# Trunk with two expert layers: routing work moved inside the shared expert, the last rows' modulation inputs and the last scatter split

## What was changed

- The gate row products of the second norm stand ahead of the conditioning products, and the copy of the gate stands between the two norms of ScalarE. Table loads of ScalarE are called for ahead by an operation on an unused tile.
- Second norm: half of the eight modulations goes to VectorE. In layer 0 the conditioning products are spread around the transposes and the router. In layer 1 four of the eight now stand between the last scatter of layer 0 and the first transposes ("the last rows" of `ada_w`, group 2), and their weights are loaded ahead of those of `w_grp` and `w_out`.
- Shared expert: the positions, the count of blocks and the list are computed between its parts. The second split of x moves behind the count; the shared hidden values come after `block_list`.
- The last scatter of each layer multiplies all of `yh` first, then `yl`, and releases the residual of the first 128 rows halfway. The final rows are scaled and stored in halves of 512 columns.

```diff
@@ -90 @@
         stat = sb("stat", [P, 4])
+        unused = sb("unused", [P, 1])
         scl = sb("scl", [P, 2, KD])
@@ -233 @@
         stored = sem("stored")
+        half_scattered = sem("half_scattered")
@@ -285 @@
                       + [(("shared", 0, i), NSLOT + i) for i in range(3)])
-        odd_units = (list(zip(sect(1, "low", "high"), (6, 7, 9, 10))) + [(("grp", 1, 0), 8)]
-                     + list(zip([("out", 1, i) for i in range(4)], (11, 0, 1, 3)))
-                     + list(zip(ada(1, 2), (4, 2, 5, 6, 7, 9, 10, 8)))
+        odd_units = (list(zip(sect(1, "low", "high"), (6, 7, 9, 10)))
+                     + list(zip(ada(1, 2, range(4)), (11, 0, 1, 3))) + [(("grp", 1, 0), 8)]
+                     + list(zip([("out", 1, i) for i in range(4)], (4, 2, 5, 14)))
+                     + list(zip(ada(1, 2, range(4, KD)), (6, 7, 9, 10)))
                      + [(("shared", 1, i), NSLOT + i) for i in range(3)])
@@ -437 @@
                                      ).then_inc(more_landed[l][3 * j + n], 16)
-            sp.wait_ge(stored, 16 * TC)
+            sp.wait_ge(stored, 16 * 2 * TC)
@@ -509 @@
-            def square_sums(n):
+            def load_table(func):
+                nc.scalar.activation(unused[:], eps[:, 0:1], func)
+            def square_sums(n, between=lambda: None):
+                load_table(ACT.Sqrt)
                 if n == 0:
@@ -521 @@
                                          ).then_inc(rms_ready, 1)
+                    if c == 0:
+                        between()
@@ -635 @@
             def moe(l):
-                square_sums(2 * l + 1)
-                modulate(2 * l + 1)
-                copy_gate(l, 1)
+                square_sums(2 * l + 1, lambda: copy_gate(l, 1))
+                load_table(ACT.Sigmoid)
+                modulate(2 * l + 1, range(4))
                 act.wait_ge(halves_filled, l + 1)
...
                 act.wait_ge(shared_filled, l + 1)
-                nc.scalar.activation(shs, PS[:, 4, :], ACT.Silu).then_inc(shared_silu, 1)
+                nc.scalar.activation(shs, PS[:, 5, :], ACT.Silu).then_inc(shared_silu, 1)
                 f = main[l]
@@ -690 @@
             square_sums(4)
-            for c in range(TC):
-                act.wait_ge(out_ready, c + 1)
-                act.dma_start(out_d[c * P:(c + 1) * P, :], x[:, c, :]).then_inc(stored, 16)
+            for n in range(2 * TC):
+                c, h = n // 2, n % 2
+                act.wait_ge(out_ready, n + 1)
+                act.dma_start(out_d[c * P:(c + 1) * P, h * 512:(h + 1) * 512], x[:, c, h * 512:(h + 1) * 512]
+                              ).then_inc(stored, 16)
@@ -710 @@
                     else:
-                        V.scalar_tensor_tensor(out=x[:, c, :], in0=x[:, c, :], scalar=stat[:, c:c + 1],
-                                               in1=gates[:, 0, :], op0=ALU.mult, op1=ALU.mult).then_inc(out_ready, 1)
+                        for h in range(2):
+                            cols = slice(h * 512, (h + 1) * 512)
+                            V.scalar_tensor_tensor(out=x[:, c, cols], in0=x[:, c, cols], scalar=stat[:, c:c + 1],
+                                                   in1=gates[:, 0, cols], op0=ALU.mult, op1=ALU.mult
+                                                   ).then_inc(out_ready, 1)
@@ -721 @@
-            def split_x(l):
-                for c in range(TC):
+            def split_x(l, cs):
+                for c in cs:
                     src = x[:, c, :].rearrange("p (q k) -> p k q", k=KD)
...
                                                  in1=xh[:, c, :, :].bitcast(F32), op0=ALU.mult, op1=ALU.subtract)
-                ins.then_inc(split_ready, 1)
+                    ins.then_inc(split_ready, 1)
@@ -760 @@
-            def residual(l, which):
+            def residual(l, which, ready=None):
...
                         dve.wait_ge(out_filled, 4 * l + 2 * c + 2)
+                    else:
+                        ready(c)
                     own.step(V.tensor_tensor(xn[:, c, :].rearrange("p (b n) -> p b n", b=2), PS[:, 2 * c:2 * c + 2, :],
@@ -773 @@
-                split_x(l)
+                split_x(l, range(1))
                 if l == 0:
@@ -823 @@
+                if l == 0:
+                    take_row(1, 1)
                 dve.wait_ge(sel_ready, l + 1)
@@ -837 @@
+            def place_tokens(l):
@@ -846 @@
+            tokens, blocks, last = (need[0:E, NMORE + i:NMORE + i + 1] for i in range(3))
+            def count_blocks(l):
+                own.step(V.tensor_copy(tokens, PS[0:E, 6, HB + P:HB + P + 1]))
+                own.wait()
+                own.step(V.tensor_scalar(need[0:E, 0:NMORE], blkno[0:E, :], tokens, None, ALU.is_lt))
+                own.wait()
+                V.tensor_reduce(blocks, need[0:E, 0:NMORE], AX_X, ALU.add).then_inc(count_ready, 1)
+            def rank_blocks(l):
+                dve.wait_ge(cum_filled, l + 1)
+                own.step(V.tensor_copy(last, PS[0:E, 2, 0:1]))
+                own.wait()
+                V.tensor_scalar(over[0:E, :], slotno[0:E, :], last, None, ALU.is_ge).then_inc(over_ready, 1)
...
-                tokens, blocks, last = (need[0:E, NMORE + i:NMORE + i + 1] for i in range(3))
-                own.step(V.tensor_copy(tokens, PS[0:E, 6, HB + P:HB + P + 1]))
-                own.wait()
-                own.step(V.tensor_scalar(need[0:E, 0:NMORE], blkno[0:E, :], tokens, None, ALU.is_lt))
-                own.wait()
-                V.tensor_reduce(blocks, need[0:E, 0:NMORE], AX_X, ALU.add).then_inc(count_ready, 1)
-                dve.wait_ge(cum_filled, l + 1)
-                own.step(V.tensor_copy(last, PS[0:E, 4, 0:1]))
-                own.wait()
-                V.tensor_scalar(over[0:E, :], slotno[0:E, :], last, None, ALU.is_ge).then_inc(over_ready, 1)
                 dve.wait_ge(list_filled, l + 1)
-                own.step(V.tensor_copy(ctl[0:1, TAB_E:TAB_E + LIST], PS[0:1, 4, 8:8 + LIST]))
-                own.step(V.tensor_scalar(ctl[0:1, TAB_A:TAB_A + LIST], PS[0:1, 4, 8:8 + LIST], E - 1.0, None, ALU.min))
-                own.step(V.scalar_tensor_tensor(out=over[0:1, :], in0=PS[0:1, 4, 8 + LIST:8 + 2 * LIST], scalar=-1.0,
+                own.step(V.tensor_copy(ctl[0:1, TAB_E:TAB_E + LIST], PS[0:1, 3, 8:8 + LIST]))
+                own.step(V.tensor_scalar(ctl[0:1, TAB_A:TAB_A + LIST], PS[0:1, 3, 8:8 + LIST], E - 1.0, None, ALU.min))
+                own.step(V.scalar_tensor_tensor(out=over[0:1, :], in0=PS[0:1, 3, 8 + LIST:8 + 2 * LIST], scalar=-1.0,
                                                 in1=slotno[0:1, :], op0=ALU.mult, op1=ALU.add))
-                own.step(V.tensor_scalar(ctlf[0:1, 1:1 + TRIPS], PS[0:1, 4, 8:8 + LIST:TRIO], E - 0.5, None,
+                own.step(V.tensor_scalar(ctlf[0:1, 1:1 + TRIPS], PS[0:1, 3, 8:8 + LIST:TRIO], E - 0.5, None,
                                          ALU.is_lt))
@@ -941 @@
                 scale_x(2 * l + 1, range(1))
-                take_row(1, 1 + l)
+                if l == 1:
+                    take_row(1, 2)
                 scale_x(2 * l + 1, range(1, TC))
...
                     params(1, 1)
+                modulate(2 * l + 1, range(4, KD))
                 route(l)
+                place_tokens(l)
+                count_blocks(l)
+                split_x(l, range(1, TC))
+                rank_blocks(l)
                 for n in range(2):
...
                     one_hot(n, n).then_inc(f.hot_ready, 1)
-                dve.wait_ge(shared_silu, l + 1)
-                V.tensor_tensor(shid.rearrange("p m t -> p (m t)"), PS[:, 5, :], shs, ALU.mult
-                                ).then_inc(shared_hidden, 1)
                 for n in range(2, 4):
...
                 block_list(l)
+                dve.wait_ge(shared_silu, l + 1)
+                V.tensor_tensor(shid.rearrange("p m t -> p (m t)"), PS[:, 4, :], shs, ALU.mult
+                                ).then_inc(shared_hidden, 1)
@@ -986 @@
                     y_low(f, i + PAIRS)
-                dve.wait_ge(f.scattered, trips + PAIRS)
                 dve.wait_ge(f.gather_taken, trips * 2 + (2 * PAIRS + 1))
-                residual(l, 1)
+                residual(l, 1, lambda c: dve.wait_ge(half_scattered, l + 1) if c == 0
+                         else dve.wait_ge(f.scattered, trips + PAIRS))
@@ -1313 @@
                 n = 2 * l + 1
+                pe.wait_ge(gate_ready, 2 * l + 1)
+                gate_rows(l, 1)
                 if l == 0:
                     pe.wait_ge(params_ready, 3)
-                    ada_units(1, 1)
-                    transposes(n)
+                    ada_units(1, 1, range(3))
+                    transposes(n, range(1))
+                    ada_units(1, 1, range(3, 4))
+                    transposes(n, range(1, TC))
+                    ada_units(1, 1, range(4, 6))
                 else:
-                    ada_units(1, 2)
+                    ada_units(1, 2, range(4, KD))
```

(77 more changed lines are left out.)

## What the kernel has to compute

```python
def route(xf, w_router, bias):
    scores = jax.nn.sigmoid(xf @ w_router)
    biased = scores + bias
    grp_score = lax.top_k(biased.reshape(N, 8, 8), 2)[0].sum(-1)
    _, gidx = lax.top_k(grp_score, 4)                 # 4 of 8 groups
    ...
    _, idx = lax.top_k(jnp.where(emask, biased, -jnp.inf), 8)
    wts = jnp.take_along_axis(scores, idx, axis=1)
    return idx, wts / wts.sum(-1, keepdims=True) * 2.5

def moe_ffn(h, ...):                                  # 64 experts of width 256, one shared
    shared = (jax.nn.silu(xf @ s1) * (xf @ s3)) @ s2
    routed = sum over chosen e of wts[e] * ((silu(xf @ w1[e]) * (xf @ w3[e])) @ w2[e])
    return shared + routed

def reference(x, c, ...):
    cond = jax.nn.silu(c)
    for l in range(2):
        sh1, sc1, g1, sh2, sc2, g2 = split(cond @ ada_w[l] + ada_b[l], 6)
        h = rmsnorm(x, norm1_g[l]) * (1 + sc1) + sh1
        x = x + g1 * (even_mixer(h, ...) if l == 0 else odd_mixer(h, ...))
        h = rmsnorm(x, norm2_g[l]) * (1 + sc2) + sh2
        x = x + g2 * moe_ffn(h, ...)
    return rmsnorm(x, final_g)
```

## Where the time went without the edit

| | |
|---|---|
| median of 3 runs | 1378.79 us (1378.69 to 1382.99) |
| profiled execution, its own time | 1384.06 us |
| its span | 1382.3 us |
| PE, PEld busy | 95%, 49% |
| DVE, ACT busy | 27%, 25% |
| chain that ended last | PE 89%, DVE 6%, ACT 2%, DMA 2% |
| pair loop, one pair of experts | 15.17 us, 6 loads of 1 MB |
| DMA | 506.21 MB, mean 366 GB/s, 405 to 422 GB/s in most slices of the loops |

### One profiled run, no edit

The page is one execution under the profiler, slowest core; times in us unless marked ns, Lnnn a source line. Parts: engine busy times, 40 slices in busy tenths (PEclk is TensorE's granted clock), DMA queues, the critical chain, the costliest instruction groups (busy, mean ns, idle before and its releaser), DMA issues.

```text
span 1382.3 us, 17469 instructions
## 1 busy us (share of the span) xinstructions
PE 1318.6 (95%) x6548; PEld 679.9 (49%) x6548; DVE 379.5 (27%) x1157; ACT 351.0 (25%) x623; POOL 7.3 (1%) x31
## 2 busy tenths in 40 slices
PE   4998999999999999999997999999999999999996
PEld 1865445444544454454445746445444544544443
DVE  1395152222212222222214334222122222222123
ACT  2035131222222222222212212222222222222223
POOL 1000000000000000000000000000000000000000
PEclk9999989999999999999998998999999999999998
DMA  9997663999999999999997564699999999999992
GB/s 368 396 419 297 265 251 153 411 417 406 422 416 415 418 405 421 418 416 407 415 415 302 197 242 185 285 412 411 417 415 422 414 410 416 412 417 421 412 417 88
DMA packets 79800, 506.21 MB, mean 366 GB/s; under 512 B 8072, under 2 KB 9224, under 8 KB 23440
## 3 DMA queue, kind: packets, MB, share of 16 engines
q1 hardware_dynamic: 78880, 504.13, 89.1%
q10 hardware_dynamic: 880, 1.52, 0.3%
HBM read 504.57 MB, written 1.05 MB: 366 GB/s over the span
## 4 chain that ended last, share of the span: by engine, by line
PE 89%; DVE 6%; ACT 2%; DMA 2%; issue 0%; SPq 0%; DVEq 0%; ACTq 0%
PE PS L1221 32%; PE PS L1253 17%; PE PS L1204 10%; PE PS L1264 9%; PE PS L1191 4%; PE PS L1170 4%; DVE gates L1014 3%; PE PS L1348 2%; PE PS L1238 2%; DMA ring<-in_ada_w 2%; PE PS L1134 2%; PE PS L1378 1%; PE PS L1230 1%; PE PS L1297 1%; ACT hT L530 1%; PE PS L1277 1%
## 5 line engine op out<-in xcount | busy, mean ns | idle before, releaser
L1253 PE MATMUL PS<-ring,hidT 128*64 128x512 f32 x1024 | 233.8, 598 | 2.1 <-DVE hidT L923 2.1
L1221 PE MATMUL PS<-ring,xn 128*64 128x512 f32 x1024 | 226.8, 595 | 0.0
L1221 PE MATMUL PS<-ring,xg 128*64 128x512 f32 x1024 | 226.8, 595 | 0.0
L1204 PE MATMUL PS<-hot,xh 128*128 128x256 f32 x512 | 142.3, 311 | 6.3 <-DVE hot L880 4.7
L1221 PEld LDWEIGHTS PS<-ring,xn 128*64 128x64 f32 x1024 | 70.7, 137 | 130.3 <-issue 127.9
L1221 PEld LDWEIGHTS PS<-ring,xg 128*64 128x64 f32 x1024 | 70.7, 137 | 130.2 <-issue 127.9
L1204 PE MATMUL PS<-hot,xl 128*128 128x256 f32 x512 | 127.9, 282 | 0.0
L1253 PEld LDWEIGHTS PS<-ring,hidT 128*64 128x64 f32 x1024 | 67.8, 136 | 120.5 <-issue 109.6
L1204 PEld LDWEIGHTS PS<-hot,xh 128*128 128x128 f32 x512 | 98.1, 192 | 57.3 <-issue 49.2
L624 ACT ACTIVATE hid<-PS 128x256 f32<-128x256 f32 (+1 forms) x66 | 25.3, 384 | 344.5 <-PE PS L1221 333.5
L1264 PE MATMUL PS<-yh,hotT 128*128 128x512 f32 x264 | 105.2, 398 | 1.2 <-DVE yl L937 1.2
(11 more groups left out here) (208 smaller groups left out, 987.0 us busy)
## 6 DMA issues: line engine op xcount, KB each, us to landing
ring<-in_moe_w SPq DMA_DIRECT2D x402, 1024.0 KB, 10.3
ring<-in_ada_w SPq DMA_DIRECT2D x48, 1024.0 KB, 13.7
ring<-in_ev_w_in SPq DMA_DIRECT2D x10, 1024.0 KB, 15.6
ring<-in_sh_w SPq DMA_DIRECT2D x6, 1024.0 KB, 11.0
ring<-in_ev_w_out SPq DMA_DIRECT2D x4, 1024.0 KB, 11.8
ring<-in_od_w_in SPq DMA_DIRECT2D x4, 1024.0 KB, 17.6
ring<-in_od_w_out SPq DMA_DIRECT2D x4, 1024.0 KB, 14.3
x<-in_x SPq DMA_DIRECT2D x1, 1024.0 KB, 5.5
```

Source lines behind the costliest of these rows:

```text
L1204: ins = M(PS[:, 7, o:o + GW], half[:, c, k, :], hot[:, gp, c, :], start=(n == 0), stop=(n == 3))
L1221: ins = M(PS[rows, 6, :], xg[gp][:, k, tokens], w13[:, :, k, :], start=(k == 0), stop=(k == KD - 1))
L1253: ins = M(PS[rows, 4 + h, :], hidT[:, j, rows], slot_view(slots[2][0], 2)[:, j, h * 512:(h + 1) * 512], start=(j == 0), stop=(j == 1))
```

## Expected

TensorE was taken to bound the kernel, nearly all in the unchanged pair loop; removed waits of 1 + 3.3 + 4.1 + 4.2 + 2.2 = 14.8 us plus 2 us of clock gave 1362 us, range 1355 to 1368.

## Measured

Run time went down by 1.3%.

| | before | after |
|---|---|---|
| median | 1378.74 us (4 runs, 1377.54 to 1382.99) | 1361.28 us (4 runs, 1360.34 to 1364.46) |
| profiled execution, its own time | 1384.06 us | 1361.52 us |
| its span | 1382.3 us | 1359.8 us |
| mean granted clock in it | 0.981 | 0.991 |

The ratio is 0.9872, 95% interval 0.9846 to 0.9898: 17.5 us faster by these medians. The two spans are 22.5 us apart, because the profiled execution of before had a lower clock (0.981) than its fastest runs (0.987 to 0.989). With the experiments before was timed again, in one round 14 times (median 1383.46 us, 1377.54 to 1387.47) and in another 15 times (median 1382.99 us, from 1375.62 us at a mean granted clock of 0.989 to 1387.26 us at 0.978); against these medians the change is worth about 22 us. The kernel after was timed 4 times only.

A forecast was written before the change was run, and what follows sets the result against it.

The forecast's parts named there:

- sum of waits: Whole kernel: removed TensorE waits of 1 + 3.3 + 4.1 + 4.2 + 2.2 = 14.8 us.
- clock term: Behind the hole between layers and in the shared expert: TensorE's clock may stay high with fewer gaps, 2 us added.
- Waits ahead of the routers: Expert-stage heads: ACT copies split over two engines, layer 0 products around transposes; 3.3 us layer 0, 4.1 layer 1.
- Shared expert: Shared expert covers positions, count and list; 2.4 us wait and late list chain go; net 2.1 us a layer.
- forecast wait of 0.7 us for the shared hidden values: Shared expert: a new 0.7 us wait, since the hidden values now come after the list.
- Between the layers: Hole before layer 1: projections 2 us sooner, counted as 1; 3.5 us of conditioning products moved in, credited to layer 1.
- half scatter and table load: Between layers: half scatter ready about 1.6 us earlier and 1.28 us table load off the path start projections 2 us sooner.
- The fear that projections and expert loads slip by 16 us: Strongest opposite case: moved conditioning weights land late, loads slip some 16 us, 1379 us or more; chance of slower 0.02.
- End: Kernel end: 1.6 us from the half scatter and about 0.6 from smaller stores, 2.2 us together.
- one window at 0.50: Stretch behind the hole between the layers: TensorE's clock was read at 0.50 in the profile before.

## Looking back

### Why the prediction was right

The forecast was 1362 us (1355 to 1368); 1361.28 was measured. The direction and the mechanism of the waits were right. That the total came out so near is luck: a sum of waits that was too large (14.8 us, about 12 measured) met a clock term that was much too small (2 us, 6 to 9 measured).

The main cause of the 17.5 us is idle TensorE taken out ahead of the routers, the first gather and the down products of the shared expert, and it pays twice. The waits themselves are about 12 us. This is an estimate: within the runs of one kernel the time rises by about 0.37 us for each us at half clock, and with that taken off, before is 1364.0 us and after 1352.3 us. The rest is the clock, at half (1.2 GHz) behind most idle stretches of before: 9 us by the mean of all runs and about 6 by the first medians, so between a third and somewhat under a half of the gain. The proof is the kernel before with 17 useless products put into its idle stretches: no wait removed, mean clock from 0.982 to 0.992, and 1373.02 us against 1382.99. From there to the 1361.28 us of the kernel after, at nearly the same clock (0.990), are 11.7 us, which are the waits once more.

TensorE's default state is the throttled one and activity releases it, says the Trainium skill in "TensorE: Matmul & The Clock Gate", section "What's actually happening". The trace agrees in the main: with the useless products ahead of it the router took 1.97 us and not 3.70. It is not so behind every wait: in layer 1 of before, the first down products behind a wait of 2.4 us took 1.72 us, at full clock.

Point by point:

- *Waits ahead of the routers, 3.3 us in layer 0 and 4.1 in layer 1.* Nearly right. From the end of the output product to the first shared up product, layer 0 went from 18.34 to 13.21 us; 2.3 of these 5.1 us are router and logits at full clock, which leaves 2.9. Layer 1 went from 18.33 to 13.98 us, 0.6 of it clock, which leaves 3.8. With the modulations all on ScalarE again, and gate rows and conditioning products in their old places, the kernel took 1364.17 us, 2.9 more.
- *Shared expert, 2.1 us a layer.* Right in the waits. From the first shared up product to the first expert's up product, 32.56 us became 27.63 in layer 0, 2.7 of the 4.9 us by clock (up products 15.44 to about 13.9, first down products 3.13 to 1.98), and 31.29 became 27.56 in layer 1, about 1.9 of the 3.7 by clock. The forecast wait of 0.7 us for the shared hidden values is 0.7 and 0.6 us. With the positions, count and list behind the shared expert's products again, the kernel took 1370.81 us, 9.5 more. Of this, 2.0 us are a wait that this undoing brought with it, and about 3 us are clock (mean 0.988 against 0.990, some 8 us more at half clock), which leaves 4.5 to 5 against the 4.2 of the sum. Moving the second split of x belongs to this part: it stands for 3.2 us of VectorE (1.08 and 2.11) ahead of the expert choice. It was not run alone.
- *Between the layers, 1 us beside the 3.5 us moved there.* Too large, and here lies most of what the sum of waits had too much. The stretch is 0.4 us shorter, and 1.3 us of that is the clock of the transposes (3.24 us before, 1.89 after), so that its waits are 1 us longer. Without the four early conditioning units it is 1.9 us shorter than before, as the prediction had reckoned (2 us) for half scatter and table load. With them, the last of their 1 MB loads ends the hole: TensorE waits 3.0 us for them in three pieces, the transposes begin at 735.4 us, and the stretch is 1.5 us longer. In layer 1 the units saved 1.8 us and not 3.5, because the router behind them fell to half clock (3.57 us against 1.97 without them). Their net worth is 0.6 us of span and 1 us at full clock: of the forecast 3.5 us, 1.5 went to the DMA queue and 1.6 to the clock. The fear that projections and expert loads slip by 16 us did not come true: both pair loops take 486.2 us as before.
- *End, 2.2 us: 1.6 by the half scatter, 0.6 by smaller stores.* The number is right (2.1), the smaller part is not. VectorE waits 1.0 us for the residual's input and not 2.4, which is 1.4. From there to the first reciprocal of the final norm it takes 4.8 us and not 5.4: the table load of 1.28 us, at 1374.66 us before, no longer lies on this path. The scaling and storing in halves gained 0.1 us, from that reciprocal to the end of the span 5.8 us against 5.9.
- *Clock, 2 us.* This is the term that was mis-sized: 6 us by the first medians and 9 by all runs. The profile before held it. The rows of 15.83 us for 32 shared up products (64 records) against 13.88 at full clock, the routers' 3.70 against 1.94, the transposes' 3.24 against 1.89 and the mixer's 29.64 against 27.91 give, with logits and the first down products, 5 us in layer 0, 3 behind the hole and 4 in layer 1. All but the 1.6 us of layer 1's router were collected, 10.6 us between the two profiled executions, whose spans are 22.5 us apart. The prediction had one window at 0.50 and did not price the rest.

What stays open: why in layer 1 the router of the kernel after still takes 3.57 us, while without the early units it takes 1.97 after the same wait of 1.8 us; why the clock differs from one execution of a kernel to the next; and what the scatter by parts is worth in a run by itself.

### What to carry to other kernels

Price idle time of TensorE as the wait plus what the next stage loses at half clock: look for the same instructions in two places of one trace, and take the difference of their durations. Where a wait can't be removed, products that nothing reads may be put into it if they are shorter than the wait: products of twice the length gave 1383.37 us and no gain. And of work moved into a hole whose weights arrive by a full DMA queue, what lands late is lost: 1.5 of 3.5 us here.

### What the runs showed of the hardware

- Half clock costs 0.36 to 0.38 us of this kernel's time per us that it lasts. A likely reason, not shown by a run of its own, is that some of it falls on waits: from 1368 to 1383 us of before the mean clock was 0.72, while TensorE worked for 2.15 us.
- The Trainium skill puts the penalty of throttled time at that time x (1 - K/N), where K of N clock pulses pass, a half here ("TensorE: Matmul & The Clock Gate", section "Terms"). The runs give less, and they decide.
- One kernel, unchanged, spread over 11.6 us in 15 runs (1375.62 to 1387.26) in step with its mean granted clock (0.989 to 0.978). That is more than half of what this change gains, so a comparison needs the clock beside each time.
- A float32 product of 128x128 by 128x512 takes 0.86 us at full clock (1.72 us for two down products) and leaves two records in the trace (x26 for 13 products). The estimate of 5.6 us for 13 of them, 0.43 us each, is the time of one record for a product; they took 11.16.
